# Fused attention: weight transposes and product first, scores of the unit ahead last, within a step of the prompt

## The chip, the cores and the metric

The kernel runs on one core of one Trainium2 chip. The metric is the device time of one launch in microseconds. Of the engines, TensorE is written PE, its weight loads PEld, VectorE DVE, ScalarE ACT, GpSimd POOL and SyncE SP.

## What is computed

One layer of a decoder step, for a prompt of 2048 tokens and for 8 sequences of 4 new tokens that have a cache of 8192 positions. Half of the heads are dilated: each query reads its keys in three windows of different stride, and the three results are merged. The other half are differential: two softmax maps, the second taken off the first.

```python
# each layer
#   h = x + W_out . concat[ DilatedMix(qa,ka,va), DiffAttn(qb,kb,vb) ]   (q/k/v from ONE projection of RMSNorm(x))
#   y = h + W_down . relu(W_up . RMSNorm(h))**2
def diff_attention_core(q, k, v, valid, lam):
    e = q.shape[-1]
    sc = jnp.einsum('nqhce,nkhce->nhcqk', q, k).astype(jnp.float32) * (e ** -0.5)
    a = jax.nn.softmax(jnp.where(valid, sc, -jnp.inf), axis=-1)
    wts = a[:, :, 0] - lam * a[:, :, 1]
    return jnp.einsum('nhqk,nkhe->nqhe', wts, v.astype(jnp.float32))
```

The sampled tokens run through the same attention against the paged cache. All is float32.

## The kernel before

Three stages follow each other: `project` (norm and projection), `attend` (all attention) and `mlp` (output projection and MLP). The change is in `attend`, which works on two jobs at once: the prompt's attention and the decode attention of the eight sequences.

The prompt is cut into units `u`. Units 0 to 127 are dilated: 16 groups of 8, of which four work on near windows and four on strided classes; each has one part. Units 128 to 191 are differential: four head pairs of 16 tiles of 128 queries, and tile t has t//4 + 1 parts of up to 512 keys (`n_parts`). The prompt's list goes through the units, and in each unit through steps `j`, as many as the longer of the unit and the unit whose scores are made now has parts (`steps`). Work on a unit is spread over several units' steps:

- `scores` (line 978) makes the scores of part j of the unit ahead, `scored(u)`: u + 3 in the dilated half, u + 2 in the differential half. They go into two PSUM banks `b_s`, one for each map, and wait until DVE has emptied them (`s_used`).
- `biased` (L1394) is DVE's side: it adds the mask from those banks into `b_w` and takes the minimum; behind a unit's last part, L1399 takes the minimum over the parts.
- `exps` (L1237) is ACT's exponential, of `exped(u)`: u + 2 or u + 1.
- `invert` (L1406 to L1414, differential units alone) is DVE's difference of the two maps, of `exped(u)`, in the last step of the unit; it waits for the exponentials.
- `turn_keys` (L1015) transposes part j of unit u itself into a `turn` bank; in the differential half it waits for `invert` (`lin_ready`). `copies` on ACT (L1248) or DVE (L1427) moves the bank into `b_wT`.
- `product` (L1050) multiplies the part before this one with the values.
- At the end of a dilated group, `distances` and `coefs` (L1435 to L1447) on DVE give the merging coefficients, `spread_coefs` (L1063) on PE spreads them as soon as the next unit's step begins, and `merge` (L1456 to L1466) applies them. `put` (L1475) does the like for four differential tiles.

The decode list has small items: groups of four cache transposes (L1104, copied to `c_kT` by ACT, L1294, and DVE, L1506, in turn), cache scores (L1119), the transposes of probabilities (L1130), cache values (L1146), and for each sequence seven edge steps (among them L1160, L1169, L1179, L1187, L1207). The three `turn` banks are shared by both jobs.

The order of each engine's instructions is written out by hand. On PE, ACT, DVE and SP the function `together` runs one step of the prompt and then the number of decode items that `PACE` has for that step; `PACE` is worked out from fixed costs when the program is built. All of one engine's instructions are done in that order.

```python
def together(prompt, decode):
    for count in PACE:
        next(prompt)
        for _ in range(count):
            next(decode)
```

SP issues the loads of queries, keys and values of the prompt and of the cache's keys, each behind a wait for the work that frees the buffer; POOL issues the loads of the cache's values.

Of the kernel before, what the change touches and what calls it, by code (L numbers as in the profile page):

```python
# [434 lines left out]
def attend(nc, io, keep):  # L435
# [19 lines left out]
    n_parts = lambda u: tile_of(u) // 4 + 1 if is_diff(u) else 1  # L455
# [3 lines left out]
    def width(u, j):  # L459
        if is_diff(u):  # L460
            return min((j + 1) * 512, (tile_of(u) + 1) * P) - j * 512
        return (level(u) + 1) * P if by_class(u) else min(tile_of(u) + 1, 2) * P
# [132 lines left out]
    with ExitStack() as ctx:  # L595
# [121 lines left out]
        def wait(eng, sem, value):  # L717

            if value > 0:
                eng.wait_ge(sem, value)  # L720
# [3 lines left out]
        def v_landed(n):  # L724

            return sum(16 * (4 if x < NDIL else 1) for x in range(n % VB, n + 1, VB))
# [26 lines left out]
        with nc.Block() as block:  # L753
# [199 lines left out]
            def _(pe):  # L953
                def key_pieces(u, j):

                    first = block_of(u) // 4 * 4
                    if is_diff(u):
                        return [((first + j) % KB, slice(0, width(u, j)), 0, width(u, j))]
                    if by_class(u):
                        runs, at = [], 0  # L960
                        for i in range(level(u) + 1):
                            s = (first + i) % KB
                            if runs and runs[-1][0] + runs[-1][1] == s:
                                runs[-1][1] += 1
                            else:
                                runs.append([s, 1])
                        out = []
                        for s, many in runs:
                            out.append((slice(s, s + many), u % 4, at, many * P))
                            at += many * P  # L970
                        return out
                    t = tile_of(u)
                    if t % 4:
                        return [((first + t // 4) % KB, slice((t % 4 - 1) * P, (t % 4 + 1) * P), 0, 2 * P)]
                    tiles = [x for x in (t - 1, t) if x >= 0]
                    return [((first + x // 4) % KB, slice(x % 4 * P, (x % 4 + 1) * P), i * P, P) for i, x in enumerate(tiles)]

                def scores(u, j):

                    n, qc = part0[u] + j, block_of(u)  # L980
                    kc = qc // 4 * 4 + (j if is_diff(u) else level(u))
                    a = qc % QB
                    if is_diff(u) or u % 8 == 0:
                        pe.wait_ge(k_in[kc % KB], 32 * (kc // KB + 1))
                    if j == 0:
                        pe.wait_ge(q_in[a], 32 * (qc // QB + 1))
                    wait(pe, s_used, 2 * n)
                    pieces = key_pieces(u, j)
                    for slot, pick, at, cols in pieces:
                        for x, y, first, last in ((q_hi, k_hi, True, False), (q_hi, k_lo, False, False),  # L990
                                                  (q_lo, k_hi, False, True)):
                            for mp in range(2):
                                h = slice(mp * HD, (mp + 1) * HD)
                                if by_class(u):
                                    rows = x[a][h, :].rearrange("k (a r) -> k r a", r=4)[:, u % 4, :]
                                    keys = y[h, slot, :].rearrange("k b (t r j) -> k (b t) r j", t=4, r=4)[:, :, pick, :]
                                else:
                                    rows = x[a][h, tile_of(u) % 4 * P:(tile_of(u) % 4 + 1) * P]
                                    keys = y[h, slot, pick]
                                ins = nc.tensor.matmul(s_ps[mp][:, at:at + cols], rows, keys, start=first, stop=last)  # L1000
                    ins.then_inc(s_full, 1)
# [26 lines left out]
                def product(u, j):  # L1028
                    n = block_of(u)
                    if is_diff(u):  # L1030
                        n = n // 4 * 4 + j
                        pe.wait_ge(v_in[n % VB], v_landed(n))
                    elif u % 8 == 0:
                        pe.wait_ge(v_in[n % VB], v_landed(n))
                    elif u % 8 == 4:
                        pe.wait_ge(c_in[n % CB], 16 * (n // CB + 1))
                    if j == 0 and u % OT == 0:
                        wait(pe, o_taken, u // OT)
                    cols, maps = width(u, j), packs(u, j)
                    for k in range(len(maps)):  # L1040
                        after_copy(pe, turn_keys_no[u, j, k])
                    at = slice(u % OT * P, (u % OT + 1) * P)
                    rows = P if is_diff(u) else HD
                    for b in range(cols // P):
                        for k in range(len(maps)):
                            e = copy0[u] + j * len(maps) + k
                            for i, mp in enumerate(maps[k]):
                                h = slice(mp * rows, (mp + 1) * rows)
                                to = i * cols + b * P
                                ins = nc.tensor.matmul(o_ps[h, at], value_at(u, j, b)[:, h], wT[e % WB][:, to:to + P],  # L1050
                                                       start=(j == 0 and b == 0), stop=(j == n_parts(u) - 1 and b == cols // P - 1))
                    ins.then_inc(wT_used, 1)
# [25 lines left out]
                def prompt():  # L1078
                    for u in range(-AHEAD, NU):
                        x = scored(u)  # L1080
                        for j in steps(u):
                            if x is not None and j < n_parts(x):
                                scores(x, j)
                            if j == 0 and group_end(u - 1) is not None:
                                spread_coefs(group_end(u - 1))
                            if u >= 0 and j < n_parts(u):
                                turn_keys(u, j)
                                if is_diff(u) and u % OT == OT - 1 and j == n_parts(u) - 1:
                                    spread_inverse((u - DIFF0) // OT)
                                if part0[u] + j:  # L1090
                                    product(*part_at[part0[u] + j - 1])
                            yield
                    product(*part_at[-1])

# [257 lines left out]
            def _(dve):  # L1352
# [117 lines left out]
                def put(g):  # L1470
                    dve.wait_ge(wT_used, part0[DIFF0 + (g + 1) * OT])
                    after_copy(dve, turn_inv_no[g])
                    b = (NDIL + g) % OB
                    dve.wait_ge(o_out[b], 16 * ((NDIL + g) // OB))
                    nc.vector.tensor_tensor(o[b][:], o_ps[:], inv_rows[:], ALU.mult).then_inc(o_taken, 1)  # L1475

                def prompt():
                    for u in range(-AHEAD, NU):
                        x, y = scored(u), exped(u)
                        for j in steps(u):  # L1480
                            last = j == len(steps(u)) - 1
                            if x is not None and j < n_parts(x):
                                biased(x, j)
                            if j == 0 and group_end(u - 1) is not None:
                                merge(group_end(u - 1))
                            if u >= 0 and j < n_parts(u):
                                copies(u, j)
                                if j == 0 and u > DIFF0 and u % OT == 0:
                                    put((u - DIFF0) // OT - 1)
                            if j == 0:  # L1490
                                if group_end(u + 1) is not None:
                                    distances(group_end(u + 1))
                                if group_end(u) is not None:
                                    coefs(group_end(u))
                            if last and y is not None and is_diff(y):
                                invert(y)
                            yield
                    put(NG - 1)
# [837 lines left out]
```

## Time and profile before

| | us |
|---|---|
| median of 3 runs | 4006.55 (4004.82 to 4008.26) |
| the profiled execution | 4008.4 |
| its span | 4006.8 |
| PE busy in the span | 3703.2 (92%) |
| DVE busy | 2360.9 (59%) |
| ACT busy | 1570.7 (39%) |

The profile is one execution. Busy time is the time in which an engine has an instruction running; for a group of instructions it is the union of their times. Idle time is put down to what ended it: an instruction of another engine, a DMA, or "issue", when nothing that the profile shows was waited for. L1394 is line 1394 of the kernel. The page of the profile is read first for the engine that is busiest, then the views of the trace for the stage that the change touches.

### The profile page before, as it was taken

Reading aid. Unit: us, or ns where it says so; the run is one execution under the profiler, and the core shown is the slowest. Engines: PE = TensorE matmul, PEld = TensorE weight load, DVE = VectorE, ACT = ScalarE, POOL = GpSimd, SP = SyncE. Lnnn points to the kernel's source line nnn. Section 1 sums busy time; section 2 is a strip of 40 time slices with the busy share of each in tenths; the row PEclk is TensorE's granted clock in tenths of the full one; section 3 lists DMA queues with packets and bytes.
Section 4 is the critical chain, followed back from the end, with each engine's and each line's share of the span. In section 5 each row is a group of like instructions: output and inputs, shape, how many; then the busy total and the mean of one; then the engine's idle time right before and its main releaser. Section 6 shows DMA issues by size and latency. Waiting matters only on the chain. (4 is left out here: it accounts for less than half of the span.)

```text
span 4006.8 us, 69226 instructions
## 1 busy us (share of the span) xinstructions
PE 3703.2 (92%) x24074; PEld 3143.2 (78%) x24074; DVE 2360.9 (59%) x5009; ACT 1570.7 (39%) x3039; POOL 356.3 (9%) x615
## 2 busy tenths in 40 slices
PE   7997799698989988989898699999999999999998
PEld 6885687466766666666666499999999999999998
DVE  4444343264555566666666566767767676676665
ACT  2222122253544443544444344444434434443433
POOL 0003000021212121222212000000000000000000
PEclk9998899698989998999989899999999999999999
DMA  5785763686868676867667344335434434433432
GB/s 176 250 280 176 262 220 109 189 277 205 281 199 285 210 267 205 277 198 281 213 224 240 112 150 134 115 114 155 119 93 150 136 104 139 146 114 110 140 113 70
DMA packets 529360, 725.20 MB, mean 181 GB/s; under 512 B 45688, under 2 KB 355192, under 8 KB 528025
## 3 DMA queue, kind: packets, MB, share of 16 engines
q1 hardware_dynamic: 480057, 502.32, 40.5%
q0 software_dynamic: 48128, 218.14, 15.9%
q8 instruction: 178, 2.92, 0.3%
q14 instruction: 133, 1.09, 0.1%
q10 hardware_dynamic: 864, 0.73, 0.1%
HBM read 653.30 MB, written 134.61 MB: 197 GB/s over the span
## 5 line engine op out<-in xcount | busy, mean ns | idle before, releaser
L2157 DVE TENSOR_TENSOR d_y<-d_y,d_dps 128x416 f32<-128x416 f32 x640 | 371.9, 586 | 246.5 <-PE d_dps L1822 246.5
L1820 PE MATMUL d_dps<-d_u_hi,d_down_hi 128*128 128x416 f32 x1280 | 459.1, 359 | 11.6 <-DVE d_y L2157 11.6
L1822 PE MATMUL d_dps<-d_u_hi,d_down_lo 128*128 128x416 f32 x1280 | 452.5, 353 | 0.0
L1822 PE MATMUL d_ups<-d_h_hi,d_up_lo 128*128 128x416 f32 x1280 | 451.0, 352 | 0.0
L1820 PE MATMUL d_ups<-d_h_hi,d_up_hi 128*128 128x416 f32 x1280 | 450.2, 352 | 0.0
L1821 PE MATMUL d_dps<-d_u_lo,d_down_hi 128*128 128x416 f32 x1280 | 448.8, 351 | 0.0
L1821 PE MATMUL d_ups<-d_h_lo,d_up_hi 128*128 128x416 f32 x1280 | 446.9, 349 | 0.0
L1104 PE MATMUL turn<-ident,c_k 128*128 128x128 f32 x2304 | 322.4, 281 | 42.5 <-DMA c_k<-in_k_cache 14.8
L761 POOL DMA_DIRECT2D c_v<-in_v_cache x512 | 276.8, 541 | 941.2 <-issue 941.2
L1104 PEld LDWEIGHTS turn<-ident,c_k 128*128 128x128 f32 x2304 | 256.4, 143 | 111.1 <-issue 51.4
L408 PE MATMUL a_zps<-a_w_hi,a_xT_hi 128*128 128x512 f32 (+1 forms) x816 | 330.3, 405 | 10.6 <-DVE a_w_lo L337 7.5
L410 PE MATMUL a_zps<-a_w_hi,a_xT_lo 128*128 128x512 f32 (+1 forms) x816 | 327.3, 401 | 0.0
L409 PE MATMUL a_zps<-a_w_lo,a_xT_hi 128*128 128x512 f32 (+1 forms) x816 | 324.9, 398 | 0.0
L1506 DVE COPY c_kT<-turn 128x512 f32<-128x512 f32 x288 | 197.7, 690 | 175.7 <-PE turn L1104 175.2
L2099 DVE TENSOR_TENSOR d_up_lo<-d_up_raw,d_up_hi 128x1024 fp32r<-128x1024 f32 x200 | 244.1, 1221 | 96.3 <-ACT d_up_hi L1943 96.1
L1248 ACT COPY b_wT<-turn 128x512 f32<-128x512 f32 (+2 forms) x264 | 138.7, 525 | 321.7 <-PE turn L1015 321.0
L1820 PEld LDWEIGHTS d_dps<-d_u_hi,d_down_hi 128*128 128x128 f32 x1280 | 241.6, 189 | 17.5 <-DVE d_y L2157 13.3
L1949 ACT CAST d_down_hi<-d_down_raw 128x2048 fp32r<-128x2048 f32 x80 | 152.7, 1908 | 253.9 <-PE d_dps L1822 253.6
L1943 ACT CAST d_up_hi<-d_up_raw 128x1024 fp32r<-128x1024 f32 x200 | 208.1, 1041 | 98.3 <-PE d_ups L1822 95.7
L1821 PEld LDWEIGHTS d_dps<-d_u_lo,d_down_hi 128*128 128x128 f32 x1280 | 241.8, 189 | 6.0 <-issue 2.6
L1821 PEld LDWEIGHTS d_ups<-d_h_lo,d_up_hi 128*128 128x128 f32 x1280 | 240.4, 188 | 4.4 <-issue 0.8
L1822 PEld LDWEIGHTS d_dps<-d_u_hi,d_down_lo 128*128 128x128 f32 x1280 | 241.3, 189 | 1.9
(215 smaller groups left out, 6759.2 us busy)
## 6 DMA issues: line engine op xcount, KB each, us to landing
c_v<-in_v_cache POOLq DMA_DIRECT2D x512, 256.0 KB, 5.2
c_k<-in_k_cache SPq DMA_DIRECT2D x512, 256.0 KB, 4.5
d_up_raw<-in_w_up SPq DMA_DIRECT2D x160, 512.0 KB, 4.3
d_down_raw<-in_w_down SPq DMA_DIRECT2D x80, 1024.0 KB, 5.5
out_ka_win<-in_ka_state POOLq DMA_DIRECT2D x8, 4064.0 KB, 15.5
out_va_win<-in_va_state POOLq DMA_DIRECT2D x8, 4064.0 KB, 27.1
d_up_raw<-in_w_out SPq DMA_DIRECT2D x40, 512.0 KB, 3.9
a_x<-in_x_prompt SPq DMA_DIRECT2D x32, 512.0 KB, 4.8
```

What stands on the lines that cost most here:

```text
L408: nc.tensor.matmul(dst, x_hi, w_hi[i][:, c, :], start=(c == 0), stop=False)
L409: nc.tensor.matmul(dst, x_hi, w_lo[i][:, c, :], start=False, stop=False)
L410: m = nc.tensor.matmul(dst, x_lo, w_hi[i][:, c, :], start=False, stop=(c == KC - 1))
L761: eng.dma_start(dst[:, g, :], io[src[0]][bass.ds(page, 1)].rearrange("o p d -> (o p) d")).then_inc(landed, 16)
L1104: ins = nc.tensor.transpose(turn[n % TURNS][:, g * P:(g + 1) * P], ck[h % HK][:, g, p * P:(p + 1) * P], keep["ident"][:])
L1506: nc.vector.tensor_copy(kT[:, e % 4, e // 4 * 512:(e // 4 + 1) * 512], turn[n % TURNS][:]).then_inc(copied[1], 1)
L1820: nc.tensor.matmul(dst, w_hi, x_hi, start=first, stop=False)
L1821: nc.tensor.matmul(dst, w_hi, x_lo, start=False, stop=False)
L1822: return nc.tensor.matmul(dst, w_lo, x_hi, start=False, stop=last)
L1943: nc.scalar.copy(up_hi[n % UB][:], up_raw[n % 2][:]).then_inc(up_hi_ready, 1)
L2099: nc.vector.tensor_tensor(up_lo[n % UB][:], up_raw[n % 2][:], up_hi[n % UB][:].bitcast(F32), ALU.subtract).then_inc(up_lo_ready, 1)
L2157: nc.vector.tensor_tensor(part, part, d_ps[k % DB][:, 0:W], ALU.add).then_inc(d_used, 1)
```

## The change

Within a step of the prompt, PE makes the scores of the unit ahead after the spreading of coefficients, the transposes and the product, where it made them before all of these. DVE takes these scores (`biased`) after `merge`, `copies` and `put`, where it took them before all of these. The decode items stand behind the prompt's step as before; nothing else is changed.

```diff
@@ prompt() on PE
                         for j in steps(u):
-                            if x is not None and j < n_parts(x):
-                                scores(x, j)
                             if j == 0 and group_end(u - 1) is not None:
                                 spread_coefs(group_end(u - 1))
                             if u >= 0 and j < n_parts(u):
...
                                 if part0[u] + j:
                                     product(*part_at[part0[u] + j - 1])
+                            if x is not None and j < n_parts(x):
+                                scores(x, j)
                             yield
@@ prompt() on DVE
                             last = j == len(steps(u)) - 1
-                            if x is not None and j < n_parts(x):
-                                biased(x, j)
                             if j == 0 and group_end(u - 1) is not None:
                                 merge(group_end(u - 1))
                             if u >= 0 and j < n_parts(u):
                                 copies(u, j)
                                 if j == 0 and u > DIFF0 and u % OT == 0:
                                     put((u - DIFF0) // OT - 1)
+                            if x is not None and j < n_parts(x):
+                                biased(x, j)
                             if j == 0:
                                 if group_end(u + 1) is not None:
                                     distances(group_end(u + 1))
```

## Rows read from the trace of the kernel before

**Rows 1.** The page, part 1: busy time, share of the span, instructions.

```profile
PE 3703.2 (92%) x24074; PEld 3143.2 (78%) x24074; DVE 2360.9 (59%) x5009; ACT 1570.7 (39%) x3039; POOL 356.3 (9%) x615
```

**Rows 2.** Windows of both halves: length, busy PE, PEld, DVE, ACT, POOL, clock, DMA.

```profile
790.00:1415.00 625.00, 577.24 (x5520) 407.62 (x5512) 348.94 (x1069) 287.69 (x859) 129.25 (x239) 0.94 0.75 243
1415.00:2245.00 830.00, 740.84 (x6234) 526.51 (x6234) 518.56 (x1499) 377.21 (x771) 175.30 (x322) 0.94 0.69 231
```

**Rows 3.** Waits of PE, 1415 to 2245: who for whom, us, times, longest.

```profile
PE c_s L1119 <- issue: 18.7, 14, 3.1
PE b_s L1000 <- DVE b_part L1394: 11.3, 16, 1.1
PE turn L1015 <- DVE b_w L1414: 9.5, 21, 1.5
PE turn L1104 <- ACT c_kT L1294: 7.1, 11, 1.1
PE turn L1130 <- ACT c_prob L1305: 6.3, 9, 0.8
PE turn L1130 <- ACT b_wT L1248: 6.2, 6, 2.2
PE c_s L1169 <- DVE c_below L1576: 6.0, 4, 3.2
PE turn L1104 <- DVE c_kT L1506: 5.7, 6, 2.2
...
PE turn L1015 <- DVE c_kT L1506: 3.9, 6, 1.2
```

**Rows 4.** Timeline at a unit's end: start, length, engine, instruction, [idle before, releaser].

```profile
1427.53 0.28 PE L1000 MATMUL b_s<-b_k_hi,b_q_lo 64*128 64x128 f32 x2
...
1428.05 0.28 DVE L1394 CUSTOM_DVE_ANT_0 b_w<-b_s,b_bias_causal 128x128 f32<-128x128 f32 x1
...
1428.70 0.50 PE L1000 MATMUL b_s<-b_k_hi,b_q_hi 64*128 64x512 f32 x2 [0.31 <-DVE b_part L1394]
...
1429.97 0.66 PE L1015 MATMUL turn<-ident,b_w 128*128 128x128 f32 x4 [0.31 <-DVE b_w L1414]
```

**Rows 5.** Groups by form, 1415 to 2245: busy us, mean ns, idle before, releasers.

```profile
L1104 PE MATMUL turn<-ident,c_k 128*128 128x128 f32 x1312 | 181.2, 279 | 15.8 <-ACT c_kT L1294 7.1 <-DVE c_kT L1506 5.7 <-ACT b_wT L1248 2.1
...
L1394 DVE CUSTOM_DVE_ANT_0 b_w<-b_s,b_bias_causal 128x512 f32<-128x512 f32 x224 | 145.7, 688 | 37.1 <-PE b_s L1000 33.0 <-issue 0.5
...
L1119 PE MATMUL c_s<-c_kT,c_q_rows 128*32 128x256 f32 x1344 | 85.1, 395 | 22.9 <-issue 18.7 <-ACT c_kT L1294 4.2
L1146 PE MATMUL c_o_ps<-c_v,c_pT 128*32 128x512 f32 x672 | 80.8, 598 | 0.4 <-ACT c_pT L1311 0.4
...
L1130 PE MATMUL turn<-ident,c_prob 128*128 128x128 f32 x84 | 16.8, 282 | 13.6 <-ACT c_prob L1305 6.3 <-ACT b_wT L1248 6.2 <-ACT c_kT L1294 0.9
...
L1394 DVE CUSTOM_DVE_ANT_0 b_w<-b_s,b_bias_causal 128x128 f32<-128x128 f32 x30 | 7.4, 286 | 1.1 <-PE b_s L1000 1.1
```

**Rows 6.** Timeline at a dilated group's end: scores ahead, then the group's coefficients.

```profile
817.21 0.29 PE L1000 MATMUL b_s<-b_k_hi,b_q_lo 64*128 64x256 f32 x2
...
819.59 0.17 DVE L1447 TENSOR_TENSOR b_mix_coef<-b_factor,b_whole 128x16 f32<-128x16 f32 x1
```

**Rows 7.** Waits of PE in the dilated half, 790 to 1415.

```profile
PE turn L1104 <- DVE c_kT L1506: 2.7, 3, 1.3
...
PE turn L1104 <- DMA c_k<-in_k_cache: 1.9, 1, 1.9
```

**Rows 8.** Idle PE and the clock: timeline row, then windows of 1 us.

```profile
1440.07 1.12 PE L1015 MATMUL turn<-ident,b_w 128*128 128x128 f32 x4 [1.15 <-DVE b_w L1414]
...
1439.00:1440.00 1.00, 0.00 (x0) 0.00 (x0) 0.96 (x3) 0.64 (x2) 0.00 (x0) 0.80 0.88 326
1440.00:1441.00 1.00, 0.93 (x5) 0.94 (x6) 0.87 (x3) 0.00 (x0) 0.00 (x0) 0.50 1.01 402
...
2196.00:2197.00 1.00, 0.00 (x0) 0.00 (x0) 1.00 (x3) 0.00 (x0) 0.41 (x1) 1.00 0.84 221
```

## The prediction

> **What bounds the kernel now.** I read the page first: TensorE (PE) is busy for 92% of the span [rows 1], so time that PE loses is likely to be time that the kernel loses. Then the windows: the stage that the diff touches has two halves, which meet at about 1415 us. In the dilated half PE is busy 577 of 625 us, in the differential half 741 of 830 us, so 48 and 89 us are idle there [rows 2]. DVE is 62% busy in the second half and ACT 45%: neither is full, but PE, DVE and ACT hand tiles to each other in an order written out by hand, and each engine works its own list strictly in order. So the third view is the list of what PE waited for, and the fourth the timeline at one of the places where it waited.
>
> The waits of the differential half [rows 3] fall into three lots. Two belong to the prompt's own hand-overs: scores that wait until DVE has emptied the score banks (11.3 us, 16 times), and weight transposes that wait for the difference of the two softmax maps, which `invert` writes (9.5 us, 21 times). 22.9 us are waits of transposes for a free `turn` bank, which ACT or DVE has to copy out (7.1, 6.2, 5.7 and 3.9). 31.0 us (18.7, 6.3 and 6.0) are hand-overs inside the decode work. No wait of the product for its transposed weights is among the rows: the product already lags its transposes by one part.
>
> The timeline [rows 4] shows the place that matters, the end of a unit. The last part's scores of the unit ahead end at 1427.53 + 0.28 = 1427.81. DVE takes them at 1428.05 with `biased`, then runs the minimum, the reciprocals and the first subtraction of `invert` for the next unit. Only then can PE transpose that unit's first part, at 1429.97. From the end of the scores to that transpose are 2.16 us. In that time PE had one group of cache transposes and the first scores of the unit after (from 1428.70) to do, and idled 0.31 us twice.
>
> **The change, part by part.** No instruction is added or removed. In each step PE now does transposes and product first and scores last, and DVE does its copies, `merge` and `put` first and `biased` after them. The lists of ACT, SP and POOL stay as they are.
>
> *Unit ends in the differential half.* The chain of rows 4 stays: scores of the last part, `biased`, `invert`, first transpose of the next unit. What stood on PE between its two ends was the rest of the step (transposes and product), the decode items of the step, and the next step's scores. After the change scores end the prompt's part of a step and the transposes begin the next one, so only the decode items of one step are left. I price the chain at 2.16 us where the last part is 128 columns wide. `biased` costs 7.4/30 = 0.25 us per map at 128 columns and 145.7/224 = 0.65 us at 512 [rows 5], so two maps add 0.27 us for each further 128 columns: 2.43, 2.70 and 2.97 us at 256, 384 and 512. At a head pair's tiles 0 and 1 the next unit is short and needs no minimum over parts; there I take 2.32 and 2.72 us. `invert` follows `biased` in the same step at tiles 0 to 13 of each of four head pairs, 56 times (tiles 14 and 15 score only one part, in their first step). The chains sum to 12 x 2.16 + 12 x 2.43 + 12 x 2.70 + 12 x 2.97 + 4 x 2.32 + 4 x 2.72 = 143 us.
>
> The cover: `PACE`, fixed before the program runs and untouched, gives the decode items of each step. Their prices [rows 5]: a group of four cache transposes costs 181.2/(1312/4) = 0.55 us, and in the 42 chunks of this half cache scores cost 85.1/42 = 2.03, cache values 80.8/42 = 1.92, the transposes of the probabilities 16.8/42 = 0.40. Twelve of the 56 steps have nothing or a very small edge step (27.3 us uncovered), 12 have one group (21.5), 9 two (13.9), 6 three or four (5.4), and 17 have scores, values or a long edge step (6.2; I count the two long edge steps as full cover). Together PE would stall 74 us. The 11.3 and 9.5 us of today stand at the same hand-overs and are contained in this, so the net is 74 - 20.8 = +53 us.
>
> *Group ends in the dilated half.* There the coefficients of a group are computed on DVE right behind `biased`, and PE spreads them as the first thing of the next unit's step; today scores stand in between. From the end of scores to the end of the coefficients I read 817.21 + 0.29 = 817.50 to 819.59 + 0.17 = 819.76, 2.3 us [rows 6]. Of the 16 group ends, by the same list and prices, two have next to nothing behind the scores, two one group, and the others 1.0 us or more: 2 x 2.3 + 2 x 1.75 + some 3 = +11 us. Elsewhere in this half a transpose needs an exponential from two steps earlier, and its cover of a whole step remains: nothing.
>
> *What else moves.* `merge` and `put` now run ahead of `biased`, so they are no longer behind a wait for scores, but bias and cache copies stand behind their wait for the product; the sum of DVE's work in the step is the same. PE's whole wait for a cache copy by DVE in the dilated half is 2.7 us [rows 7], which bounds this at about -3 to +3: nothing taken. On SP, the loads of queries and keys stand behind a wait for scores that come later in the step by the transposes and product, and the cache keys' loads are queued behind them. PE waited for `c_k` from the cache once in that half, for 1.9 us [rows 7]; loads run halves of a chunk ahead, so nothing, and at most a few us. POOL's list waits for cache values alone.
>
> *The bank and decode waits.* Each goes either way. PE now reaches the decode items directly behind scores, while DVE still has `biased` to do ahead of its cache copies (worse; I bound it by a doubling, 22.9 us); but ACT gets its weight copies earlier in the step, and during each stall at a unit end DVE and ACT catch up (better, at most all of 22.9 + 31.0 = 53.9 us). 56 of the 184 steps of this half hold a stall; I take that share, 30%, as the relief: -16 us.
>
> *The clock.* PE was idle for 1.6 to 2.4 us within a short stretch at eight places of the differential half (the first at 1439, the last at 2196 [rows 8]). Six were followed by a fall of the granted clock to 0.50, the 1.2 GHz level; the last one was not. In the first, PE ran from 1440 to 1443 at 0.50, and four transposes that take 0.66 us [rows 4] took 1.12 [rows 8]; 3.3 us at half speed lose 1.65 us. Twenty of the 56 stalls come out at 1.8 us or more, the size of those eight. If three in four of them bring a fall, that is 15, less the 6 that are there today: about ten new ones, +16 us; between none and all twenty, 0 to +33.
>
> The Trainium skill (TensorE: Matmul & The Clock Gate, section "HAM oscillation — how this bites in real kernels") says that bursts of matmuls with idle gaps between them make the clock gate fall back again and again, and that the half-speed stretch behind each gap is paid on top of the gap. It speaks against this change; taken to the letter for each of the long stalls, the clock term would be +33 instead of +16. This trace agrees for six gaps of eight.
>
> Sum: +53 + 11 + 16 - 16 = +64 us. The profiled execution took 4008.4 us, 1.9 above the median of the runs, so 4008.4 + 64 - 1.9 = 4070 us.
>
> **The rivals.** *The gaps cost twice* (4110 to 4125): every long stall brings a fall of the clock (+33), and the bank waits double (+23) instead of shrinking: +53 + 11 + 33 + 23 = +120, 4126. For it: six of eight. Against it: a slower PE gives DVE and ACT more time, so both at once are unlikely.
> *The stall only moves* (about 4015): what PE waits at unit ends it no longer waits in the decode items: +53 + 11 - 54 = +10 and no fall of the clock, 4016. For it: DVE and ACT have slack. Against: the hand-overs of rows 3 are spread over all steps, and only a third of the steps hold a stall.
> *Faster* (about 3990): today DVE comes to `biased` behind cache copies that PE has just issued, because scores follow directly on the decode items; after the change, transposes and product give DVE that time, all of 11.3 + 9.5 + 22.9 = 43.7 us goes, and the chain of rows 4 shortens because half of it was DVE's lag. The price decides at 43.7/56 = 0.78 us per unit end: at 0.5 us the change gains 43.7 - 28 = 16 us, 3990. Against it: in rows 4 DVE took the scores 0.24 us after they ended, so there is hardly a lag to remove, and my mean is 74/56 = 1.3 us.
>
> **How the numbers follow.** The forecast has 0.52; the gaps that cost twice 0.18; the stall that only moves 0.18, a bit under half of it within 0.2%; the faster case 0.12, of which two thirds by over 0.2%. About 0.2%, 8 us, is what a measurement of this kernel can tell from no change. So faster 0.08, same 0.12, slower 0.80. The range takes in the bounds of relief, bank waits and clock: 53 + 11 - 54 = +10 gives 4016, +120 gives 4126; I write 4015 to 4125.
>
> **What would show it.** In the profile after, PE's wait of the transposes for `invert` should grow from 9.5 to some 60 us or more over about 50 times, that of the scores for empty banks should all but go, and a wait of the coefficient spreading for `mix_coef` of about 10 us should appear in the dilated half. The differential half should be longer than 830 us by some 50, and show more slices below full clock. The prediction is wrong if the wait for `invert` stays under 30 us, if DVE still starts `biased` late, or if the decode waits shrink by as much as the new stalls add.

## The result and the profile after

The changed kernel takes 4108.91 us (4106.4 to 4111.18, 4 runs) beside 4005.69 us for the kernel before: a ratio of 1.0262, 95% interval 1.0244 to 1.028. It is slower by 103 us. The forecast was 4070, in a range of 4015 to 4125; the sign is right and the size is 39 us short.

The page of the profile after (part 1: busy us, share of the span, instructions; the span is 4104.9 us, 98.1 us longer than before) has the same instructions and nearly the same work on DVE and ACT as [rows 1], and 16 us more busy time on PE:

```profile
PE 3719.1 (91%) x24074; PEld 3154.9 (77%) x24074; DVE 2355.6 (57%) x5009; ACT 1570.9 (38%) x3039; POOL 356.3 (9%) x615
```

The windows of the two halves, with the columns of [rows 2]; the second holds the same 6234 matmuls as there:

```profile
790.00:1427.00 637.00, 574.97 (x5544) 410.66 (x5542) 346.90 (x1071) 287.35 (x862) 129.11 (x238) 0.94 0.74 238
1427.00:2340.00 913.00, 760.28 (x6234) 535.28 (x6234) 516.10 (x1500) 378.97 (x771) 175.47 (x323) 0.93 0.63 210
```

The dilated half is 12 us longer (637 for 625), the differential half 83 us (913 for 830), the rest of the span 3 us. In the differential half PE is idle 152.7 us for 89.2, and busy 760.3 us for 740.8 with the same 6234 matmuls.

The waits of PE in that half (who for whom, us, times, longest), beside [rows 3]:

```profile
PE turn L1015 <- DVE b_w L1414: 66.1, 43, 3.3
PE c_s L1119 <- issue: 23.0, 16, 4.2
PE turn L1015 <- DVE c_kT L1506: 16.4, 18, 3.2
PE turn L1104 <- DVE c_kT L1506: 10.2, 12, 3.3
PE c_s L1169 <- DVE c_below L1576: 6.6, 4, 3.2
PE turn L1130 <- ACT c_prob L1305: 6.3, 9, 0.8
PE turn L1130 <- ACT b_wT L1248: 5.1, 4, 2.0
PE turn L1104 <- ACT c_kT L1294: 3.3, 5, 0.9
```

The transposes' wait for `invert` has grown from 9.5 to 66.1 us. The scores' wait for empty banks, 11.3 us before, is no longer in the list. Waits for a cache copy by DVE have grown from 5.7 + 3.9 to 10.2 + 16.4 us, and the two largest behind ACT's copies have shrunk from 7.1 + 6.2 to 3.3 + 5.1 us.

The same unit's end as in [rows 4], in the timeline after:

```profile
1441.48 0.28 PE L1000 MATMUL b_s<-b_k_hi,b_q_lo 64*128 64x128 f32 x2
...
1442.01 0.28 DVE L1394 CUSTOM_DVE_ANT_0 b_w<-b_s,b_bias_causal 128x128 f32<-128x128 f32 x1
...
1443.93 0.66 PE L1015 MATMUL turn<-ident,b_w 128*128 128x128 f32 x4 [1.58 <-DVE b_w L1414]
```

The scores end at 1441.76 and the transposes start at 1443.93: 2.17 us, where it was 2.16. The chain is unchanged. In it PE has one group of cache transposes, no longer the scores of the unit after, and its idle time there is 1.58 us instead of twice 0.31.

A few microseconds later the same timeline shows a wait that is not at the end of the chain:

```profile
1446.98 1.53 PE L1104 MATMUL turn<-ident,c_k 128*128 128x128 f32 x12
1447.22 0.69 DVE L1394 CUSTOM_DVE_ANT_0 b_w<-b_s,b_bias_causal 128x512 f32<-128x512 f32 x1 [3.35 <-PE b_s L1000]
...
1448.45 1.28 DVE L1506 COPY c_kT<-turn 128x512 f32<-128x512 f32 x2
1449.84 1.93 PE L1119 MATMUL c_s<-c_kT,c_q_rows 128*32 128x256 f32 x32 [1.33 <-issue]
```

DVE had stood idle for 3.35 us, then took the scores, and only behind them two cache copies, from 1448.45 to 1449.73. The cache scores that read those copies start at 1449.84, behind 1.33 us in which PE was idle; the profile names no releaser for them, but they start 0.11 us after the second copy ends. Over the differential half DVE waits for the prompt's scores for 214.5 us, and waited 41.8 before. Both rows are from the list of DVE's waits, after and then before:

```profile
DVE b_w L1394 <- PE b_s L1000: 214.5, 126, 5.2
```

```profile
DVE b_w L1394 <- PE b_s L1000: 41.8, 66, 2.1
```

### The profile page after: what moved, and what is told of

The parts are those of the page before. It is cut to its first block and busy times, and to the rows that moved or that the text cites. A ratio compares the mean times of both kernels' runs of the same rounds, so it can differ in the third digit from the quotient of the medians.

```text
span 4104.9 us, 69226 instructions
## 1 busy us (share of the span) xinstructions
PE 3719.1 (91%) x24074; PEld 3154.9 (77%) x24074; DVE 2355.6 (57%) x5009; ACT 1570.9 (38%) x3039; POOL 356.3 (9%) x615
## 5 line engine op out<-in xcount | busy, mean ns | idle before, releaser
L1394 DVE CUSTOM_DVE_ANT_0 b_w<-b_s,b_bias_causal 128x512 f32<-128x512 f32 (+3 forms) x320 | 182.5, 608 | 216.8 <-PE b_s L1000 216.7
L1015 PE MATMUL turn<-ident,b_w 128*128 128x128 f32 x1112 | 192.9, 298 | 89.5 <-DVE b_w L1414 66.1
L1015 PEld LDWEIGHTS turn<-ident,b_w 128*128 128x128 f32 x1112 | 131.8, 150 | 169.1 <-DVE b_w L1414 95.2
L1294 ACT COPY c_kT<-turn 128x512 f32<-128x512 f32 x288 | 168.0, 584 | 231.4 <-PE turn L1104 229.9
L1949 ACT CAST d_down_hi<-d_down_raw 128x2048 fp32r<-128x2048 f32 x80 | 152.7, 1908 | 253.8 <-PE d_dps L1822 253.8
```

Source lines behind the costliest of these rows:

```text
L1015: ins = nc.tensor.transpose(turn[n % TURNS][:, to:to + P], w[:, at:at + P], keep["ident"][:])
```

## The experiments

The first theory was that of the prediction: the stall arises at unit ends, from scores over `biased` and `invert` to the transposes. Its rival was that every step pays, since scores come late and DVE's other work queues behind `biased`. Where a kernel has lines added, its line numbers are a few higher.

**Each half alone.** A condition `late(u, j)` says in which steps PE and DVE take the new order.

```diff
+    late = lambda u, j: is_diff(u)
...
-                            if x is not None and j < n_parts(x):
+                            if x is not None and j < n_parts(x) and not late(u, j):
                                 scores(x, j)
...
                                     product(*part_at[part0[u] + j - 1])
+                            if x is not None and j < n_parts(x) and late(u, j):
+                                scores(x, j)
```

The same is done on DVE with `biased`. For the dilated half the condition is `not is_diff(u)`.

> The new order in the differential half alone, the dilated half in the old order. Theory: the halves are independent, and the differential one cost 83 us of the 98: about 4089 (4080 to 4098). Rival (the loss of one half hangs on the state that the other leaves): off by more than 15 us from that.

> The new order in the dilated half alone. Theory: 12 us of the loss, about 4018 (4010 to 4024). Rival: within 4 us of before, if the 12 us were an artefact of where the halves are cut.

Measured: 4094.81 us, ratio 1.0235 (1.0207 to 1.0262), for the differential half, and 4015.34 us, 1.0034 (1.0018 to 1.0049), for the dilated one, beside 4004.1 us before. That is +91 and +11 us by the medians, about the 103 of both. The two losses are separate, and the windows had put them in the right places.

**`invert` ahead of `biased`.** On the changed kernel, DVE writes the difference for the next unit before it takes the late scores.

```diff
+                            if last and y is not None and is_diff(y):
+                                invert(y)
                             if x is not None and j < n_parts(x):
                                 biased(x, j)
...
-                            if last and y is not None and is_diff(y):
-                                invert(y)
```

> The changed kernel with one more move on DVE: invert of the next unit ahead of biased in a unit's last step. Theory (the chain scores, biased, invert, transpose at unit ends): the wait of the transposes for invert falls from 66.1 us to under 15, most of the 16.4 us behind it for cache copies and of the 19 us of slower clock go too, and the time is 4010 to 4035. Rival (what costs is that scores come late and cache copies on DVE queue behind biased in every step): the time stays above 4070.

Measured: 4068.07 us, ratio 1.0166 (1.0149 to 1.0183). It gives back some 40 us of the 103, and lies between the two expectations. Its waits, of PE and then of ACT, in the differential half:

```profile
PE turn L1015 <- DVE b_w L1414: 28.3, 21, 3.3
...
PE turn L1015 <- DVE c_kT L1506: 14.8, 17, 2.4
PE b_s L1000 <- DVE b_part L1394: 10.3, 16, 1.3
```

```profile
ACT b_w L1237 <- DVE b_shift L1399: 91.9, 38, 5.5
```

DVE's own wait at `invert` for those exponentials, in the same half:

```profile
DVE b_inv L1406 <- ACT b_w L1237: 22.0, 18, 2.5
```

The wait for `invert` falls from 66.1 to 28.3 us, not to under 15. In exchange the scores wait for their banks again (10.3 us), and ACT's exponentials wait 91.9 us for the minimum that `biased` ends with, where they waited 34.6 in the changed kernel. DVE waits 22.0 us for exponentials at `invert`, where it waited 2.1 in the changed kernel. `invert` now holds up `biased`, `biased` the exponentials, and these hold up the next `invert`. So the chain through `invert` is a real part of the loss, but a place on DVE for it that costs nothing there is not to be had by this swap.

**The control in the old order.**

```diff
+                            if last and y is not None and is_diff(y):
+                                invert(y)
                             if x is not None and j < n_parts(x):
                                 biased(x, j)
                             if j == 0 and group_end(u - 1) is not None:
                                 merge(group_end(u - 1))
```

> The kernel before with invert ahead of biased in a unit's last step, as the control to e1_invert_first. Theory: in the old order the chain is covered by transposes, product and the next scores, so the place of invert is worth little: within 12 us of before, the waits of transposes for invert (9.5 us) down and those of scores for the banks (11.3 us) up. Rival (invert's place is worth the same 40 us in any order): 3965 to 3980.

Measured: 4086.52 us, ratio 1.0189 (1.0171 to 1.0208). Both expectations fell: the same swap that gains 40 us in the new order costs 80 in the old one. Its lists of PE's and of DVE's waits name the price:

```profile
PE b_s L1000 <- DVE b_part L1394: 83.5, 40, 4.3
```

```profile
DVE b_inv L1406 <- ACT b_w L1237: 33.3, 20, 3.2
```

PE's next scores need the banks that `biased` empties. In the old order `biased` takes a unit's last scores at once and `invert` comes behind it; with the edit `invert` stands ahead of it, and DVE first waits there for the exponentials, 33.3 us in all (5.6 before). A late `biased` is the dearest of DVE's moves that were tried.

**All of DVE's prompt work ahead of `biased`, then the decode work too.** The first moves `distances` and `coefs` as well as `invert`; the second is that kernel with the step's end put ahead of `biased`, so that the cache copies of the step go first.

```diff
                                 invert(y)
+                            yield
                             if x is not None and j < n_parts(x):
                                 biased(x, j)
-                            yield
```

> The changed kernel with distances, coefs and invert all ahead of biased on DVE. Theory: as e1_invert_first, and the part of the dilated loss that comes from coefficients behind biased goes too: 3 to 10 us under e1_invert_first. Rival (the dilated loss is cache copies behind biased): within 3 us of e1_invert_first.

> e6_all_first with biased on DVE moved once more, behind the decode items of its step, so that cache copies no longer queue behind it. Theory (what is left over before, some 56 us, is mostly cache copies and maxima behind biased): 4015 to 4035. Rival (what is left is the scores themselves coming too late for the exponentials and invert): no gain or a loss, 4060 to 4090.

Measured: 4061.8 us, ratio 1.0152 (1.0135 to 1.0169), 6 us under the kernel with `invert` alone, but with intervals that overlap: inconclusive. And 4166.11 us, 1.0388 (1.037 to 1.0405), for the second: 104 us worse than without it. The rival's sign holds and its size doesn't; in PE's waits up to 2350 us that of the scores for their banks is 116.6 us, where it was 10.3 in the kernel without this move:

```profile
PE b_s L1000 <- DVE b_part L1394: 116.6, 99, 2.7
```

`biased` behind cache copies costs time; what cache copies behind `biased` cost, these two runs don't show. There is no order of DVE among those tried that repairs late scores.

**Late in the last step of a unit alone, and in all but the last.** The conditions are `is_diff(u) and j == len(steps(u)) - 1` and `is_diff(u) and j < len(steps(u)) - 1`.

> The new order only in the last step of each differential unit, the old order in all other steps and in the dilated half. Theory: the chain through biased and invert at unit ends is the larger part of the 89 us that the differential half alone cost (e2_diff_only): about +50 to +65, 4055 to 4070. Rival (every step pays about the same, because cache copies queue behind biased): 56 of 184 steps, +30 or less, under 4035.

> The new order in all steps of differential units but the last one of each. Theory: these 120 steps hold no chain to a transpose and cost only what the cache copies behind biased cost, some 15 to 30 us: 4020 to 4035. Rival (every step pays the same): +55 or more, above 4058.

Measured: 4040.29 us, ratio 1.0082 (1.0066 to 1.0099), and 4056.21 us, 1.0117 (1.01 to 1.0134), beside 4006.2 before: +34 and +50 us. Neither theory had that. The waits for `invert` explain why the two kernels don't split what they were meant to split, first of the last step alone, then of all the others:

```profile
PE turn L1016 <- DVE b_w L1417: 13.7, 29, 2.8
```

```profile
PE turn L1016 <- DVE b_w L1417: 50.7, 34, 3.2
```

With the last step alone in the new order, the next unit begins in the old order: its scores stand ahead of its transposes, and the wait is only 13.7 us. With all the other steps in the new order the next unit begins with transposes, and the wait is 50.7 although the last scores are early in their step. A unit's end of that kernel shows it:

```profile
1697.34 0.28 PE L1001 MATMUL b_s<-b_k_hi,b_q_lo 64*128 64x128 f32 x2
...
1697.87 0.28 DVE L1397 CUSTOM_DVE_ANT_0 b_w<-b_s,b_bias_causal 128x128 f32<-128x128 f32 x1
...
1699.79 0.66 PE L1016 MATMUL turn<-ident,b_w 128*128 128x128 f32 x4 [2.17 <-DVE b_w L1417]
```

At tiles 2, 3, 6, 7, 10 and 11 the unit ahead has a part more than the unit itself, so its last step holds scores alone, and first and last in the step are the same. Here nothing at all stands between those scores and the next transposes, and PE idles the whole chain, 1697.62 to 1699.79. By the timeline of PE some 42 of the 51 us stand at 23 ends of this kind, with no transposes and product of the prompt behind the last scores; the rest, 9 us, are 12 ends that have them. So most of the wait for `invert` comes from the scores that no longer stand between the chain's two ends.

**More decode work behind the last scores.** The decode items of each differential unit's last step but one are done in its last step. The control is the same edit in the kernel before.

```diff
         counts[-1] += len(decode) - k
+        at = 0
+        for u in range(-AHEAD, NU):
+            many = len(steps(u))
+            if u >= DIFF0 and many > 1 and u < NU - 2:
+                counts[at + many - 1] += counts[at + many - 2]
+                counts[at + many - 2] = 0
+            at += many
         return counts
```

> The changed kernel, in which the decode items of each differential unit's last step but one are done in its last step, in the same sequence, so that more work stands on PE between the last scores and the next unit's transposes. Theory (the stall at a unit end is the chain less the decode items behind the scores): the wait of the transposes for invert falls from 66.1 us to under 35, and against the control e11_old_cover the loss is under 75 us instead of 103. Rival (the loss is in every step's hand-overs, and where the decode items stand is indifferent): the wait stays above 55 and the loss against the control stays within 15 us of 103.

> The control to e10_cover: the kernel before with the same decode items moved. Theory: its unit ends are covered already, and the larger clumps of cache transposes wait more for banks: 4006 to 4040.

Measured: 4161.53 us, ratio 1.0379 (1.036 to 1.0399), and 4044.93 us, 1.0094 (1.0076 to 1.0112), for the control. The control itself came out 5 us past its expectation. Against it the loss is 117 us, not under 75. PE's waits in the differential half of the first:

```profile
PE b_s L1007 <- DVE b_part L1401: 44.7, 44, 2.0
PE c_s L1126 <- issue: 41.4, 17, 4.4
PE turn L1111 <- DVE c_kT L1513: 21.1, 12, 4.0
PE turn L1022 <- DVE c_kT L1513: 18.7, 21, 2.1
PE turn L1137 <- ACT c_prob L1312: 18.3, 14, 3.2
...
PE turn L1022 <- DVE b_w L1421: 1.1, 2, 0.7
```

And in that of the control:

```profile
PE c_s L1126 <- issue: 29.0, 15, 3.3
...
PE turn L1111 <- DVE c_kT L1513: 14.2, 8, 3.2
PE turn L1137 <- ACT c_prob L1312: 13.5, 13, 2.4
PE b_s L1007 <- DVE b_part L1401: 10.0, 13, 1.7
```

The first half of the theory holds: with more cover the wait for `invert` is 1.1 us instead of 66.1. Its second half falls, and there the rival was right: the loss stays within 15 us of 103. Part of the other waits comes from the larger clumps of decode work alone, for the control has them too. Against the control it is above all the wait for banks that grows, by 35 us, then that of the cache scores, by 12, and the transposes of the prompt now wait 18.7 us for cache copies of DVE (3.5 in the control). The granted clock, summed over windows of 1 us, takes 92 us off full speed in that half, 56 in the control's. That all this comes from a clump that needs DVE and ACT just when they have the late scores to work on is argued, not shown. The visible wait is where the loss shows, and covering it did not bring the loss down.

**A shorter `invert` ahead of the cache copies.** `invert` writes the first part in its place, and the other parts behind the decode items of the step.

```diff
-                    for j in range(n_parts(u)):
+                    differ(u, range(1))
+
+                def differ(u, parts):
+                    r = u % RI
+                    for j in parts:
...
                                 invert(y)
                             yield
+                            if last and y is not None and is_diff(y):
+                                differ(y, range(1, n_parts(y)))
```

> The changed kernel, in which invert writes only its first part in the unit's last step and the other parts behind that step's decode items. Theory (the cache copies on DVE queue behind the rest of invert, and transposes wait for their banks): the waits of transposes for cache copies by DVE (16.4 and 10.2 us) fall by a third or more and the time by 8 to 20 us, 4086 to 4100. Rival (they queue behind biased alone): within 6 us of the changed kernel.

Measured: 4096.74 us, ratio 1.0227 (1.0208 to 1.0245), 12 us under the changed kernel. The transposes' waits for DVE's cache copies:

```profile
PE turn L1015 <- DVE c_kT L1512: 13.7, 19, 2.0
PE turn L1104 <- DVE c_kT L1512: 7.6, 9, 2.1
```

They fall by 5.3 of 26.6 us, less than a third. In this profile the last product of the stage ends the differential half about 5 us sooner after the last dilated product than in the changed kernel (921 against 926 us), and the dilated half, which the edit leaves alone, is 5 us shorter too. So the time came out as the theory had it and the waits did not: the queue behind `invert` is worth at most some 5 of the 12 us, and the rest is not shown to be a result of the edit.

**DVE's half of the change alone.** PE keeps the old order; DVE takes the new one.

```diff
-                            if x is not None and j < n_parts(x):
-                                biased(x, j)
                             if j == 0 and group_end(u - 1) is not None:
                                 merge(group_end(u - 1))
...
                                     put((u - DIFF0) // OT - 1)
+                            if x is not None and j < n_parts(x):
+                                biased(x, j)
```

> The DVE half of the change alone: PE in the old order with scores first, DVE in the new order with biased behind merge, copies and put. Theory (the loss comes from where PE makes the scores; DVE's own move only puts biased behind two short items at group ends and the copies of wide dilated units): 4000 to 4020. Rival (biased behind the copies is what makes it late): above 4040.

Measured: 4023.22 us, ratio 1.0041 (1.0026 to 1.0056), 3 us past the theory's end. In its profile the last dilated product is at 1427.5 us instead of 1411.1, and from there to the last product of the stage are 841 us instead of 842. So in the differential half DVE's move alone costs nothing, and the loss of that half comes only with PE's. That fits the kernel: there ACT makes all of the prompt's copies, and of what DVE now does ahead of `biased` only `put` is left, once in four units. PE's half alone was not run. In the dilated half DVE's move alone costs as much as the whole change, but not in the same way. From 790 us to the last dilated product PE is idle 8 us longer than before and busy 8 us longer, with 49.5 us taken off full speed by the clock, for 39.3; in the changed kernel it is idle 15 us longer, busy 3 us less, and the clock takes the same 39.3. With DVE's move alone DVE stands at the copies of wide units before it may take the scores (list of DVE's waits in the dilated half; the row of the kernel before is 3.9 us, 11 times, that of the changed kernel 18.6 us, 29 times):

```profile
DVE b_wT L1427 <- PE turn L1015: 59.4, 54, 2.8
```

No kernel here beats the kernel before.

## Why the prediction was right in sign and 39 us short

*Unit ends: right mechanism, +45 for +53.* The chain was priced at 2.16 us and measured 2.17; the wait came out at 66.1 us over 43 places, where "some 60 us or more over about 50 times" was forecast. Less the 9.5 and 11.3 us that stood there before, the second of which vanished as forecast, the net is +45.3 us. That the wait sits at unit ends and is the chain less its cover is shown by the two kernels with the late order in part of the steps and by the one with more decode work. The prediction's cover fits too: 52 of the 66 us stand at 27 ends with nothing or only cache transposes behind the last scores. That the wait sets the size of the loss is not shown: cover it, and the loss stays.

*The bank and decode waits: the step that failed.* It took -16 us, because DVE and ACT would catch up in each stall. By the rows, the bank waits went from 22.9 to 16.4 + 10.2 + 5.1 + 3.3 = 35.0 us and the decode hand-overs from 31.0 to 23.0 + 6.6 + 6.3 = 35.9: +17. That is 33 us from the term, most of the 39; some 5 more are the profiled executions, which lie 98 us apart and the medians 103. The prediction named the mechanism that won (PE reaches the decode items while DVE still has `biased` ahead of its cache copies) and let relief outweigh it, with a share of steps that had nothing to do with either. Only ACT's side shrank, from 7.1 to 3.3 and from 6.2 to 5.1 us. The reading that fits all rows: before, DVE took the scores while PE worked on the prompt's own transposes and product, which in the differential half hand their tiles to ACT; after, it takes them while PE works on decode items that hand theirs to DVE too. DVE's 214.5 us of waiting for scores, and cache copies that then stand behind them, are shown; that this accounts for all 17 us is argued.

*The clock: +16 forecast, +19 measured.* The same 6234 matmuls are busy for 19.4 us more, some 17 of them by the clock. Summed over windows of 1 us, the granted clock took 47.8 us off full speed before and 64.9 after, in 13 stretches and 24. The rule of the Trainium skill (TensorE: Matmul & The Clock Gate, section "HAM oscillation — how this bites in real kernels"), that gaps between bursts are paid for again in half speed, agrees with this in its direction; with a fall at each of the twenty long stalls, 33 us, the trace does not agree. The size is in part luck. Places where PE idles 1.6 us or more within three such windows, as at the prediction's eight, are 34 after the change, and a fall followed at 15 of them, less than half: the 15 falls that the prediction counted came from more places and a smaller share than its three in four of twenty. Of the falls inside this half 6 of 12 before, and 8 of 23 after, follow no gap of that size, and a stretch takes 3.7 us off full speed in the mean before and 2.7 after, not 1.65. In the dilated half 15 us more idle time brought no slower clock.

*The dilated half: +11 forecast, +12 measured, partly for another reason.* The spreading of coefficients did begin to wait for `mix_coef`, but 2.2 us, not 11. All its waits, for banks too, are 4.6 us, 0.2 before; the rest of the 15 us of idle time is spread over transposes that wait for banks and over the decode work. The move of `biased` behind DVE's copies, taken at nothing because DVE's work in a step stays the same, costs some 16 us alone; how much of the 12 it is in the changed kernel, where DVE stands at those copies for 18.6 us instead of 59.4, is not shown. So the sum of this half was right partly by luck. The bound of 3 us was read from waits of PE for cache copies; it should have asked what DVE now waits for with the scores behind it. What was taken at nothing on the loads held: PE waited 1.8 us for cache keys, 1.9 before [rows 7].

The terms close: 45 + 17 + 19 and 1 us of other waits are the 83 of the differential half; with 12 and 3 they are the 98 of the span. They must, since the idle time of a window is put down wait by wait; what each would give back if it were taken away is another question, and the experiments answer it otherwise. Of the rivals, "the stall only moves" and "faster" fell. "The gaps cost twice" was nearest: the lower end of its 4110 to 4125 is 1 us above the result, and both its terms point the right way, at about half of its prices.

What stays open is how the differential loss divides between the chain and the queue behind `biased`: each edit that took one away brought another wait.

## What to carry to other kernels

In a hand-written order over engines that work strictly in sequence, put the producer that heads the longest chain across engines first in a step, and price a later place by what then stands between the two ends of the chain. Of an instruction that moves later, ask for every engine which items queue behind the one that waits for it, and take no relief off the sum that no row shows. A wait that can be made to vanish is not yet a gain: covering 65 us of it here left the loss against its control where it was, in other waits and in the clock.
